# Five projections with the activations as the stationary operand, both token halves in step

### What does this kernel compute?

```python
x = x + mix @ w_out[l]                                        # 1024 -> 1024
h = rms_norm(x, norm2_g[l])
x = x + jnp.square(jax.nn.relu(h @ w_ff1[l])) @ w_ff2[l]      # 4096 -> 1024
...
h = h + even_mixer(rmsnorm(h, norm_even[j]), ...)   # ends with concat([ya, yb]) @ w_out_even (2048 -> 1024)
h = h + odd_mixer(rmsnorm(h, norm_odd[j]), ...)     # ends with y @ w_out_odd (1536 -> 1024)
return rmsnorm(h, final_norm)

def rmsnorm(x, g):
    y = xf * lax.rsqrt(jnp.mean(xf * xf, axis=-1, keepdims=True) + EPS_RMS)
    return (y * g.astype(jnp.float32)).astype(x.dtype)
```

### What was edited?

The outputs of w_out, ff2, even_yb, even_ya and odd_out are computed token by feature. The 128x128 block of activations is stationary (one chunk, one half of the tokens), and 512 output features of the weights move. A unit of the stream now holds two input chunks x 512 outputs, and serves both halves of the tokens (t = 0, then t = 1), which accumulate in two PSUM banks; then the other 512 outputs follow. No job of the next projection stands between these steps. The residual `x` is held token by feature (loaded again in that layout by 1 MB in the br_ssd stage, with 0.5 MB of final gains). Its sum of squares is taken by ScalarE along the row, per token. Before the next projection TensorE transposes `x` back (16 transposes of 128x128 at each of three passages), and ScalarE splits it from PSUM. The reciprocal root of the ff1 norm is now applied in the residual step of ff2. For the even and odd norms it is spread over the partitions by two small matmuls. The output is stored token by feature.

```diff
+TOKENS = {"w_out": 4, "ff2": 16, "even_yb": 4, "even_ya": 4, "odd_out": 6}
...
-    def squared(q, projections, tag=None):
...
+    def residual(q, tag=None):
+
+        name, n = CLOSES[q], TOKENS[CLOSES[q]]
+        for half in range(2):
+            for u, t in token_parts(name):
+                out.append(("tm", name, half, u, t))
+                if half == 1 and u == 0 and tag:
+                    out.append(("xt", q, 0, t))
...
+                if half == 1 and (u, t) == (n - 1, 1) and tag:
+                    out.append(("xt", q, 1, 0))
+                if u == n - 1:
+                    out.extend([("res", name, half, t)])
...
+        out.append(("xt", q, 1, 1))
+        for c in range(4, 8):
+            out.extend([("split", tag, c), ("lo", tag, c)])
+        out.append(("sq", q, 1, 1))
+        if q > 1:
+            out.extend([("xcopy", q, 2), ("xcopy", q, 3), ("stat", q)])
...
+                if k == "res":
+                    _, name, fh, t = s
+                    key = ("out", name, fh, t)
+                    dve.wait_ge(filled["proj"], filled_at[key])
...
+                    if name == "ff2":
+                        ins = dve.scalar_tensor_tensor(out=x_at(fh, t), in0=slot(key), scalar=stat(1, "inv", 1, t),
+                                                       in1=x_at(fh, t), op0=ALU.mult, op1=ALU.add)
+                    else:
+                        ins = dve.tensor_tensor(x_at(fh, t), x_at(fh, t), slot(key), ALU.add)
...
+                elif k == "sq":
+                    _, q, fh, t = s
+                    was_read(act, ("out", CLOSES[q], fh, t), "D")
+                    act.activation(sbuf_t[:, t, :], x_at(fh, t), ACT.Square, accum_out=stat(q, "sum", 1, 2 * t + fh))\
...
+                elif k == "xt":
+                    _, q, fh, t = s
...
+                    was_read(pe, ("out", CLOSES[q], fh, t), "D")
+                    for j in range(4):
+                        at = turned(q, 4 * fh + j)
+                        mm = pe.transpose(at[:, P * t:P * t + P], x_at(fh, t)[:, P * j:P * j + P], ident[:, :])
...
+                elif k == "bcast":
...
+                        pe.wait_ge(sem("diag_ready"), 2 * s[1] - 3 + t)
+                        mm = pe.matmul(slot(key)[:, P * t:P * t + P], ones[:, :], diag[:, t, :], start=True, stop=True)
...
+                elif k == "tm":
+                    _, name, fh, u, t = s
...
+                        hi, lo = parts[tag][1](c)[:, P * t:P * t + P], parts[tag][2](c)[:, P * t:P * t + P]
+                        w_hi = ring_hi[:, hi_slot[unit], 4 * m:4 * m + 4, :].rearrange("p k n -> p (k n)")
+                        w_lo = ring_lo[:, unit % RING, 4 * m:4 * m + 4, :].rearrange("p k n -> p (k n)")
+                        pe.matmul(slot(key), hi, w_hi, start=(c == 0), stop=False)
+                        pe.matmul(slot(key), lo, w_hi, start=False, stop=False)
+                        mm = pe.matmul(slot(key), hi, w_lo, start=False, stop=(c == n - 1))
+                    mm.then_inc(filled["proj"], 1)
...
-                    dve.scalar_tensor_tensor(out=A(FFR + j % 4), in0=slot(job)[:, 0:S], scalar=0.0, in1=rinv[:, :],
-                                             op0=ALU.max, op1=ALU.mult)\
+                    dve.tensor_scalar(A(FFR + j % 4), slot(job)[:, 0:S], 0.0, None, ALU.max)\
...
+                elif k == "fin":
+                    t = s[1]
+                    dve.wait_ge(sem("rms_ready"), 3 + t)
+                    dve.reciprocal(stat(4, "mean", 1, t), stat(4, "inv", 1, t)).then_inc(sem("rinv_ready"), 1); note(sem("rinv_ready"))
+                    settle()
+                    dve.tensor_scalar(out_at(1, t), out_at(1, t), stat(4, "mean", 1, t), None, ALU.mult)\
+                        .then_inc(sem("out_dve"), 1); note(sem("out_dve"))
```

More of the change, by code:

```diff
@@ L48 @@
           ("dq", 8, 8), ("nq", 8, 8), ("xbc", 24, 8), ("sz", 16, 8), ("mg", 24, 8),
[L49 to L53, removed]
+          ("br_dsa", 8, 8), ("br_nsa", 8, 8), ("br_ssd", 8, 16),
+          ("ff1", 32, 8), ("val_glu", 16, 8), ("b_val", 8, 8), ("b_gate", 8, 8),
+          ("a_gate", 8, 8), ("pool", 8, 2), ("xr", 12, 8), ("gate", 12, 8)]
+ON_VECTOR = {"br_dsa", "br_nsa", "br_ssd", "ff1", "xr"}
+TOKENS = {"w_out": 4, "ff2": 16, "even_yb": 4, "even_ya": 4, "odd_out": 6}
+TOKEN_TAG = {"w_out": "mix", "ff2": "ff", "even_yb": "yb", "even_ya": "ya", "odd_out": "ly"}
+CLOSES = {1: "w_out", 2: "ff2", 3: "even_ya", 4: "odd_out"}
 ON_POOL = {"ly": 9, "ya": 6}
@@ L68 @@
 GAIN = {"h0u": "norm1", "y": "ssd_g", "h1": "norm2", "h2u": "even_g", "h3u": "odd_g"}
-ADDED_BY = {"h1": "w_out", "h2u": "ff2", "h3u": "even_ya", "yb": "pool"}
-SQUARED = {1: "w_out", 2: "ff2", 3: "even_ya", 4: "odd_out"}
+TURNED = {"h1": 1, "h2u": 2, "h3u": 3}
 HF_ROUND = {0: 0, 2: 1, 3: 2}
@@ L94, with opening @@
 ARENA = 124
+def opening(steps):
+    out, at = [], 0
+    for s in steps:
+        if s[0] == "job":
+            n = {name: k for name, _, k in PHASES}[s[1]]
+            out += [s] * ((at + n + 7) // 8 - (at + 7) // 8)
+            at += n
+        elif s[0] == "tm" and s[4] == 0:
+            assert at % 8 == 0
+            out.append(s)
+            at += 8
+    assert at % 8 == 0
+    return out
 def schedule():
@@ L100, in schedule, with token_parts @@
     jobs = {name: [("job", name, i) for i in range(n)] for name, n, _ in PHASES}
-    def squared(q, projections, tag=None):
[L104 to L118, removed]
+    def token_parts(name):
+        n = TOKENS[name]
+        return [(u, t) for u in range(n) for t in range(NT)]
+    def residual(q, tag=None):
[5 more added lines that the diff above has]
+                    out.append(("xt", q, 0, t))
+                    if t == 1:
+                        for c in range(4):
+                            out.extend([("split", tag, c), ("lo", tag, c)])
+                        if q > 1:
+                            out.extend([("xcopy", q, 0), ("xcopy", q, 1)])
+                if half == 1 and (u, t) == (n - 1, 1) and tag:
+                    out.append(("xt", q, 1, 0))
+                if u == n - 1:
+                    out.extend([("res", name, half, t)])
+                    if not tag:
+                        out.append(("xg", half, t))
+                    if tag is None or (half, t) != (1, 1):
+                        out.append(("sq", q, half, t))
+                    if not tag and half == 0:
+                        out.append(("pre", t))
+                    if not tag and half == 1:
+                        out.append(("fin", t))
+        if not tag:
+            return
+        out.append(("xt", q, 1, 1))
+        for c in range(4, 8):
+            out.extend([("split", tag, c), ("lo", tag, c)])
+        out.append(("sq", q, 1, 1))
+        if q > 1:
+            out.extend([("xcopy", q, 2), ("xcopy", q, 3), ("stat", q)])
+        else:
+            out.append(("stat", q))
     out += [("spin", 20), ("fills", 0), ("units", 0)]
@@ L219, in schedule @@
             out.append(("split", "ff", j - 2))
-    squared(2, jobs["ff2"], "h2u")
+    residual(2, "h2u")
     out.append(("pads",))
-    pool, a_gate, even_yb = jobs["pool"], jobs["a_gate"], jobs["even_yb"]
+    pool, a_gate = jobs["pool"], jobs["a_gate"]
+    even_yb = []
+    for half in range(2):
+        for u in range(4):
+            even_yb.append([("tm", "even_yb", half, u, 0), ("tm", "even_yb", half, u, 1)])
+        even_yb[-1] += [("res", "even_yb", half, 0), ("res", "even_yb", half, 1)]
     val_glu, b_val = jobs["val_glu"], jobs["b_val"]
@@ L263, in schedule @@
     assert conv == 30
-    out += even_yb[0:3] + [("lnm", 6), ("lnm", 7)] + [("lns", c) for c in range(8)] + [("lsq", c) for c in range(8)]
-    out += [even_yb[3], ("lnv",)]
+    out += sum(even_yb[0:3], []) + [("lnm", 6), ("lnm", 7)] + [("lns", c) for c in range(8)] + [("lsq", c) for c in range(8)]
+    out += even_yb[3] + [("lnv",)]
     for c in range(8):
-        out += ([even_yb[4 + c // 3]] if c % 3 == 0 else []) + [("lnout", c)]
+        out += (even_yb[4 + c // 3] if c % 3 == 0 else []) + [("lnout", c)]
         if c >= 2:
             out.append(("split", "ya", c - 2))
-    out += [("split", "ya", 6), ("split", "ya", 7), even_yb[7]]
-    squared(3, jobs["even_ya"], "h3u")
+    out += [("split", "ya", 6), ("split", "ya", 7)] + even_yb[7]
+    residual(3, "h3u")
     for j in range(12):
         out.append(jobs["xr"][j])
-        if j == 0:
-            out += [("nsum", 3, 0), ("nsum", 3, 6), ("nsum", 3, 7), ("norm", 3)]
-        else:
+        if j == 1:
+            out += [("bcast", 3), ("spread", 3)]
+        if j > 0:
             out.append(("oconv", j - 1))
@@ L305, in schedule @@
     out += [("scanout", 10), ("scanout", 11)] + [("split", "ly", c) for c in range(9, 12)]
[L306 to L317, removed]
+    residual(4)
+    splits = {}
+    starts = opening(out)
+    for u, s in enumerate(starts):
+        if s[1] not in PLAIN:
```

(156 more changed lines are left out.)

115 lines of the change are left out of this document (65 added, 50 removed).

### Where does the old version spend its time?

One profiled execution on the slowest core, in us unless ns is written; L12 is line 12 of the kernel. 1 busy time (PEld: TensorE's weight loads), 2 busy tenths in 40 slices (PEclk: granted clock), 3 DMA queues, 4 the chain that ended last, 5 costly groups with the idle time before them and its releaser, 6 DMA issues.

```text
span 1085.7 us, 21365 instructions
## 1 busy us (share of the span) xinstructions
PE 1042.7 (96%) x8145; PEld 979.9 (90%) x8145; DVE 695.8 (64%) x1467; ACT 610.4 (56%) x1237; POOL 588.5 (54%) x448
## 2 busy tenths in 40 slices
PE   8999999999999999999999999999999998899896
PEld 8799988988889898989999999999899988889896
DVE  7869576666664425685485553332799976788864
ACT  5454557666665447764455655444434446568953
POOL 3656345454454459645534344346768875467652
PEclk9999899999999999999999999999999999999999
DMA  8234333333234442324555555555444543634442
GB/s 311 96 120 151 100 115 108 107 117 117 99 102 131 139 138 96 98 98 155 182 168 175 178 190 177 187 182 175 158 166 162 175 151 123 212 124 149 148 163 78
DMA packets 43157, 158.08 MB, mean 146 GB/s; under 512 B 4912, under 2 KB 4912, under 8 KB 42672
## 3 DMA queue, kind: packets, MB, share of 16 engines
q1 hardware_dynamic: 42912, 156.69, 43.5%
q10 hardware_dynamic: 144, 0.03, 0.0%
HBM read 155.65 MB, written 1.05 MB: 144 GB/s over the span
## 4 chain that ended last, share of the span: by engine, by line
PE 73%; DVE 14%; ACT 6%; issue 3%; POOL 2%; DMA 1%; DVEq 0%; ACTq 0%; SPq 0%; POOLq 0%
PE p_proj L1835 20%; PE p_proj L1836 19%; PE p_proj L1837 19%; PE p_score L1673 4%; PE p_proj L1820 3%; PE p_pv L1701 2%; DVE ring_lo L579 2%; ACT ring_hi L914 2%; DVE arena_r L1178 2%; PE p_turn L1683 1%; POOL ring_lo L579 1%; DVE arena L1399 1%; PE p_score L1593 1%; PE p_score L1741 1%; DVE arena_r L587 1%
## 5 line engine op out<-in xcount | busy, mean ns | idle before, releaser
L1835 PE MATMUL p_proj<-arena_r,ring_hi 128*128 128x256 f32 x2208 | 654.9, 297 | 18.8 <-POOL ring_lo L579 10.5
L1836 PE MATMUL p_proj<-arena_r,ring_hi 128*128 128x256 f32 x2208 | 626.7, 284 | 0.0
L1837 PE MATMUL p_proj<-arena_r,ring_lo 128*128 128x256 f32 x2208 | 626.3, 284 | 0.0
L579 POOL TENSOR_TENSOR ring_lo<-ring,ring_hi 128x1024 fp32r<-128x1024 f32 x178 | 427.9, 2407 | 291.7 <-ACT ring_hi L914 290.8
L1835 PEld LDWEIGHTS p_proj<-arena_r,ring_hi 128*128 128x128 f32 x2208 | 424.9, 192 | 38.1 <-issue 21.4
L1836 PEld LDWEIGHTS p_proj<-arena_r,ring_hi 128*128 128x128 f32 x2208 | 425.4, 193 | 7.4 <-issue 6.0
L1837 PEld LDWEIGHTS p_proj<-arena_r,ring_lo 128*128 128x128 f32 x2208 | 425.1, 193 | 0.0
L914 ACT ACTIVATE ring_hi<-ring 128x1024 fp32r<-128x1024 f32 x276 | 290.3, 1052 | 94.4 <-PE p_proj L1837 91.4
L579 DVE TENSOR_TENSOR ring_lo<-ring,ring_hi 128x1024 fp32r<-128x1024 f32 x98 | 125.1, 1276 | 71.9 <-ACT ring_hi L914 70.4
L688 POOL TENSOR_TENSOR sbuf_s<-sbuf_s,srow 128x256 f32<-128x256 f32 (+1 forms) x48 | 41.7, 870 | 83.1 <-DVE srow L1381 58.2
L937 ACT ACTIVATE arena_r<-arena 128x256 fp32r<-128x256 f32 x108 | 42.4, 409 | 39.8 <-DVE arena L1552 22.3
(11 more groups left out here) (287 smaller groups left out, 1163.9 us busy)
## 6 DMA issues: line engine op xcount, KB each, us to landing
ring<-w_stream SPq DMA_DIRECT2D x286, 512.0 KB, 3.3
arena<-w_tok SPq DMA_DIRECT2D x1, 1632.0 KB, 12.8
arena<-w_rgi SPq DMA_DIRECT2D x1, 1536.0 KB, 6.4
arena<-x_t SPq DMA_DIRECT2D x4, 256.0 KB, 6.5
arena<-w_cmp SPq DMA_DIRECT2D x1, 1024.0 KB, 15.7
out_t<-arena SPq DMA_DIRECT2D x4, 256.0 KB, 2.6
par<-cols SPq DMA_DIRECT2D x1, 323.0 KB, 3.3
row<-rows ACTq DMA_DIRECT2D x1, 32.0 KB, 3.5
```

Source lines behind the costliest of these rows:

```text
L579: return eng.tensor_tensor(ring_lo[:, u % RING, :, :].rearrange("p k n -> p (k n)"), ring[:, u % RING, :, :].rearrange("p k n -> p (k n)") ...
L1835: pe.matmul(slot(s)[:, 0:S], w_hi, hi, start=(c == 0), stop=False)
L1836: pe.matmul(slot(s)[:, 0:S], w_hi, lo, start=False, stop=False)
L1837: mm = pe.matmul(slot(s)[:, 0:S], w_lo, hi, start=False, stop=(c == n - 1))
```

### How long did it take before?

| what | value |
|---|---|
| three runs | 1084.55, 1085.14, 1087.7 us |
| profiled execution, span | 1085.7 us |
| PE busy | 1042.7 us (96%) |
| DVE, ACT, POOL busy | 695.8, 610.4, 588.5 us |
| matmuls with ring_hi or ring_lo weights | 3 x 2208, of 128 x 256 |
| HBM read | 155.65 MB, mean 144 GB/s |
| granted clock of PE, mean | 0.992 |

### What did the forecast say?

TensorE was taken to bound the kernel where the change acts. Terms of 12 off, 3 on, 4.5 on, 2.5 off and 5 off summed to 12 us off, 1073 us, between 1064 and 1082.

### Did it help?

Run time went down by 0.71%.

The changed kernel took 1077.29 us (median of five, 1076.77 to 1081.47) against 1087.7 us (1084.55 to 1087.99): a ratio of 0.9929, 95% interval 0.9914 to 0.9945. It is faster by 0.7%, some 7.7 us. The executions of either kernel fall into two groups some 3 us apart that differ in TensorE's mean granted clock (after the change three at 1076.8 to 1077.3 us with 0.995 to 0.996 and two at 1080.6 and 1081.5 us with 0.991 and 0.989), so the medians lie 10.4 us apart where the ratio gives 7.7. The profiled execution spans 1075.5 us.

A forecast was written before the change was run, and what follows sets the result against it.

The forecast's parts named there:

- main cause: Five projections: 1632 matmuls of 256 columns become 816 of 512; 9 to 18 us saved, 12 us off taken.
- The forecast's way to a slower kernel: 119 ns are per column, nothing saved; passages stall 4 us each, 1.5 MB loads delay weights: about 1090 us; slower at 0.09.
- The transposes and norm matmuls: On TensorE: twelve sum-of-squares matmuls go (2.6 us), 48 transposes come (about 6 us); 3 us on.
- The three passages: Between projections: last result passes 512-wide add, transpose and split before TensorE goes on; 1.5 us more each, 4.5 us on.
- The later need for inputs: Where inputs come late, and starting w_out and odd_out: chunks taken over 10 us, not within 3, wait less; 5 us off.
- The tail: At the kernel's end: loses a 1.28 us table load and most of a 1.77 us reciprocal; 2.5 us off.

### Why was the prediction right, and which of its terms were not?

The forecast was faster by 12 us, to 1073 us; measured were 1077.29 against 1087.7 us, by the ratio 7.7 us. Direction and main cause were right; the size was two thirds of the forecast.

**The main cause is the halved number of matmul instructions.** In the five projections 1632 matmuls of 256 columns, one every 120 ns, became 816 of 512 columns, one every 227 ns. 512 columns cost 107 ns more than 256, which is 0.418 ns a column, and some 13 ns stay with each instruction at the full clock. 816 x (240 - 226.7) = 10.9 us are saved. It was forecast as 12, chosen between 9 and 18, from a comparison with plain float matmuls: half of their distance of 216 ns was taken as the price of 256 columns, which left 11 ns per instruction. That halving was assumed; the 107 ns bear it out. With each wide matmul cut in two again, and the new layout, norms and tail kept, the kernel took 1087.05 us, a ratio of 1.0007 (0.9997 to 1.0018) to the kernel before. So nothing else in the change brings a net gain. The forecast's way to a slower kernel, a price per column alone by which 512 columns cost 238 ns, is refuted by the 227 ns. The 1.5 MB of extra loads, which that way also counted on, show little: the stretch that holds them, from br_dsa to w_out, took 128.6 to 130.0 us in the four kernels with the wide layout, and 130.0 us before, 1.0 to 1.4 us of a clock fall included. What the 13 ns consist of stays open: every matmul in every run came with its own load of a stationary block, so no run tells the matmul's part from the load's.

The Trainium skill, in TensorE: Matmul & The Clock Gate, section Back-to-back issue gap, gives the distance of isolated matmuls as columns / 2.4 + 2.5 ns, so by an estimate 216 ns for 512 columns, and for a stream of loads and matmuls some 131 ns at 512 columns. This trace agrees with neither: 227 ns in this format of operands, with a new stationary block each time.

**The transposes and norm matmuls came out near the forecast.** Twelve matmuls for sums of squares were to go and 48 transposes to come, 3 us on. 48 transposes at 109 ns are 5.2 us, the two spreads 0.9; ahead of the tail 18 records of 216 ns for the sums of squares go, 3.9 us: 2.2 us on. One slip: a plain float matmul of 256 columns leaves two records (the 80 of two projections left 160), so that it costs 432 ns and not 216. The sums of squares were worth twice the 2.6 us that were put down for them; a quarter of that falls in the tail.

**The three passages do not cost 4.5 us: this term was wrong in kind.** It took the residual add, transposes and splits at each passage from one projection to the next as one chain in front of the next stage, 1.5 us longer each than the wait before. But the output halves are staggered: half of the chunks are transposed and split while the second half of the outputs still runs, and the next projection starts on them. TensorE waited 0.40, 0.48 and 0.41 us at the passages, and 0.84, 0 and 0.99 us before.

**The price of that, which the forecast did not have, stands in the weight chain.** The early splits sit on ScalarE ahead of the rounding of the next weights. TensorE waited 1.37 us in ff2 and 1.66 us in even_ya, not at the passage but some 10 us behind the turn, where TensorE goes from the first 512 outputs to the other 512. With these splits spread over three units both waits were gone, and the kernel took 1073.18 us, a ratio of 0.9883 to the kernel before against 0.9929 as changed. Behind the passages new waits for weight remainders stayed, 0.75 and 0.33 us in val_glu and 0.74 us in xr; that the late splits cause them was not tested.

**The later need for inputs saved nothing to speak of, where 5 us were forecast.** A projection that takes its chunks over 10 us and not within 3 was to wait less for them. Around the layer norm TensorE idled 6.4 us in 40 before and 6.2 us in 38 after. What ends most of the idle time there is a weight remainder of GpSimd (2.5 and 2.3 us before; 2.3 us after), not the split of a chunk; consuming the chunks more slowly cannot shorten it. Where chunks did come late, weights took their place: in the first job of even_yb the three matmuls of a chunk came every 0.69 us before, where they take 0.36; after the change that is gone, and a wait of 1.04 us for a weight remainder stands there. In odd_out a wait of 0.73 us for a chunk became one of 0.78 us for weights. And a new wait of 1.73 us came: even_ya needs banks whose even_yb results VectorE adds only after the whole norm output. What the stretch did gain in this pair of profiles is the clock, 0.96 before, behind waits of 2.5 and 2.3 us, and 1.00 after; a like fall elsewhere cost 1.0 to 1.4 us. That the change prevents it is not shown: with each wide matmul cut in two, and all else kept, the clock fell 20 us later.

**The tail was sized too high: 1.7 us off, where 2.5 were forecast.** A table load of 1.28 us and most of a reciprocal were to go. The reciprocal did shrink from 1.77 to 0.16 us. The table load of 1.28 us did not go. ScalarE loads it for the first token half, and VectorE's in-order wait for that root holds up the add of the second, from the last matmul's end at 1066.4 to 1068.98 us.

The sum from w_out to the end, by the terms: 10.9 off, 2.2 on, 1.7 off, and 1.0 to 1.4 off for the clock, 11.4 to 11.8 off in all; 8.1 us off were measured (544.9 to 536.8), so by subtraction 3.3 to 3.7 us of new waits remain, of which the two at the turns are 3.0. That the forecast came near owes something to luck: its 4.5 us on for the passages and its 5 us off for the inputs were both wrong and nearly cancel, as the new waits and the clock partly do here. The profiles differ by 2.2 us more ahead of w_out, where the change hardly acts. 1.4 us of it lie in the stretch of a clock fall that both profiles of the kernel before show at 484 to 494 us. Another 0.8 us lie in the first 400 us, where the granted clock at 108 to 128 us was 0.83 before and 0.91 after. Why the clock falls in one execution and not in another is open.

### What carries over to other kernels?

Read the price of an instruction from the distance of starts in a stretch that never waits, then ask which operand may be the longer one: with 128x128 blocks of rounded floats, making the 512-wide side move saved 13 ns of 240, here 10.9 us, and the transposes of the moved layout took 5.2 us back. When work is pulled forward to shorten a passage, look at which engine's queue it now stands in: here four splits and two copies on ScalarE delayed the rounding of weights, and spreading them over three units was worth some 4 us. A wait ends by its last releaser; a forecast that shortens any other input of that wait saves nothing.

### What was not expected of the hardware?

Matmuls with a new 128x128 stationary block each came 120 ns apart at 256 columns, 227 ns at 512, and 112 ns at 128, where 66 were forecast: the loads of stationary blocks, some 268 in 30.00 us, then set the pace. Matmuls of 64 columns on blocks of 128 columns came 112 ns apart too, and matmuls of 30 columns on blocks of 64 columns 58 ns. Matmuls of 256 columns thus run within 8 ns of that floor.

The Trainium skill, in TensorE: Matmul & The Clock Gate, section LDWEIGHTS (loading the stationary operand), gives columns / 1.2 ns, by an estimate 107 ns for a block of 128 columns. The distance of 112 ns with 128 columns per matmul agrees within 5 ns; the records of the loads overlap, so no row shows the length of one.

The 13 ns are no fixed addition to every matmul either. Where the granted clock was at its lower level, 1.2 GHz, in the kernel before, the matmuls of 256 columns came 213 ns apart, which is twice the 107 ns of 256 columns and nothing more:

```profile
928.60 0.41 PE L1837 MATMUL p_proj<-arena_r,ring_lo 128*128 128x256 f32 x1
928.82 0.41 PE L1835 MATMUL p_proj<-arena_r,ring_hi 128*128 128x256 f32 x1
929.03 0.41 PE L1836 MATMUL p_proj<-arena_r,ring_hi 128*128 128x256 f32 x1
929.24 0.41 PE L1837 MATMUL p_proj<-arena_r,ring_lo 128*128 128x256 f32 x1
```
